# Moving the gathers of the second block in the first unit of an expert stage

**Profile.** The page is one execution under the profiler, slowest core; times in us unless marked ns, Lnnn a source line. Parts: engine busy times, 40 slices in busy tenths (PEclk is TensorE's granted clock), DMA queues, the critical chain, the costliest instruction groups (busy, mean ns, idle before and its releaser), DMA issues.

```text
span 503.8 us, 9827 instructions
## 1 busy us (share of the span) xinstructions
PE 432.0 (86%) x4075; PEld 325.4 (65%) x4075; DVE 228.9 (45%) x608; ACT 166.3 (33%) x317; POOL 100.0 (20%) x92
## 2 busy tenths in 40 slices
PE   1679999999999999899998999999946948568873
PEld 0349999986987877699997756666523525233531
DVE  1342260436676895477537545645450503304013
ACT  4045533464566647514447111211110101100013
POOL 3005998454344050000800000000000000000000
PEclk9959999999999999999999999999996978789988
DMA  7997986523928888795997669999999999999972
GB/s 281 412 346 216 350 263 187 167 85 105 393 89 292 290 339 335 259 392 197 420 420 318 228 263 383 397 392 411 420 423 420 420 420 423 419 421 421 411 287 88
DMA packets 54596, 161.22 MB, mean 320 GB/s; under 512 B 5801, under 2 KB 31506, under 8 KB 42770
## 3 DMA queue, kind: packets, MB, share of 16 engines
q1 hardware_dynamic: 53984, 159.96, 83.4%
q10 hardware_dynamic: 498, 0.55, 0.3%
q0 software_dynamic: 64, 0.02, 0.0%
HBM read 159.47 MB, written 1.05 MB: 319 GB/s over the span
## 4 chain that ended last, share of the span: by engine, by line
PE 54%; SPq 23%; DVE 9%; DMA 7%; ACT 4%; issue 2%; DVEq 0%
PE bank L1805 20%; SPq L675 17%; PE bank L2183 8%; DMA ring<-in_w_ada_dram 5%; PE bank L2066 5%; SPq L715 5%; PE bank L2200 4%; ACT probs L917 3%; PE bank L2139 2%; DMA ring<-in_w_expert_down_dram 2%; PE bank L1776 2%; PE bank L2230 2%; PE bank L1906 1%; DVE probs L1307 1%; PE bank L1976 1%
## 5 line engine op out<-in xcount | busy, mean ns | idle before, releaser
L574 POOL TENSOR_TENSOR ring_lo<-ring,whi 128x512 fp32r<-128x512 f32 x72 | 95.8, 1364 | 150.7 <-ACT whi L815 150.7
L2183 PE MATMUL bank<-ring,xgT 128*32 128x256 f32 (+1 forms) x480 | 61.6, 449 | 15.4 <-DMA fifth<-in_w_expert_gate_dram 6.4
L2183 PE MATMUL bank<-extra,xgT 128*32 128x256 f32 (+1 forms) x224 | 47.8, 434 | 12.3 <-DMA ring<-in_w_expert_gate_dram 6.3
L815 ACT ACTIVATE whi<-ring 128x2048 fp32r<-128x2048 f32 (+1 forms) x26 | 47.1, 1823 | 21.9 <-DMA ring<-in_w_in_dram 21.9
L2183 PEld LDWEIGHTS bank<-ring,xgT 128*32 128x32 f32 (+1 forms) x480 | 33.3, 134 | 31.2 <-issue 23.1
L1676 DVE SCALAR_TENSOR_TENSOR thg<-thg,bank 128x256 f32<-128x256 f32 x10 | 4.2, 422 | 106.9 <-ACT thg L1040 106.9
L1040 ACT ACTIVATE thg<-bank 128x256 f32<-128x256 f32 x10 | 3.8, 385 | 127.2 <-PE bank L2183 127.2
L1805 PE MATMUL bank<-whi,hThi 128*128 128x256 f32 (+1 forms) x144 | 41.0, 285 | 1.2 <-DVE hTlo L1171 1.2
L1805 PE MATMUL bank<-ring_lo,hThi 128*128 128x256 f32 (+1 forms) x144 | 40.7, 283 | 0.0
L1805 PE MATMUL bank<-whi,hTlo 128*128 128x256 f32 (+1 forms) x144 | 40.6, 282 | 0.0
L2183 PEld LDWEIGHTS bank<-extra,xgT 128*32 128x32 f32 (+1 forms) x224 | 23.8, 130 | 20.4 <-issue 18.1
(11 more groups left out here) (374 smaller groups left out, 1007.3 us busy)
## 6 DMA issues: line engine op xcount, KB each, us to landing
ring<-in_w_ada_dram SPq DMA_DIRECT2D x24, 1024.0 KB, 9.9
ring<-in_w_expert_down_dram SPq DMA_DIRECT2D x17, 1024.0 KB, 18.0
ring<-in_w_expert_up_dram SPq DMA_DIRECT2D x17, 1024.0 KB, 11.6
ring<-in_w_in_dram SPq DMA_DIRECT2D x16, 1024.0 KB, 11.2
ring<-in_w_expert_gate_dram SPq DMA_DIRECT2D x13, 1024.0 KB, 17.1
extra<-in_w_expert_gate_dram SPq DMA_DIRECT2D x7, 1024.0 KB, 13.8
extra<-in_w_expert_up_dram SPq DMA_DIRECT2D x7, 1024.0 KB, 13.0
early<-in_w_expert_gate_dram SPq DMA_DIRECT2D x6, 1024.0 KB, 11.2
```

Source lines behind the costliest of these rows:

```text
L574: ins = eng.tensor_tensor(lo[:, w], chunk(kind, n)[:, w], hi[:, w].bitcast(F32), ALU.subtract)
L815: act.activation(split_part(kind, n)[0][:, w], chunk(kind, n)[:, w], ACT.Copy).then_inc(first_hi if half == 0 else whi_ready, 1)
L2183: ins = pe.matmul(bank[2 + pb][rows_of, part * FF:(part + 1) * FF], xgT[d % 2][:, k, pb * P + j * width:pb * P + (j + 1) * width], home_of ...
```

**Starting point.**

| what | value |
|---|---|
| time, median of 3 runs | 504.96 us (504.47 to 505.56) |
| the profiled execution: its time, its span | 505.56 us, 503.8 us |
| PE busy | 432.0 us, 86% of the span |
| chain that ended last | PE 54%, the DMA queue's issue (SPq) 23%, DVE 9%, DMA 7% |
| gate and up products, from `ring` (L2183) | 480, mean 449 ns |
| down products, from `ring` (L2200) | 152, mean 596 ns |
| moved by DMA | 161.22 MB, mean 320 GB/s |

**Computes.**

```python
def hier_moe(h, ...):                      # h: (1, 256, 1024)
    ...                                    # router: top group, then its top 2 of 8 experts -> comb (256, 32)
    for e in range(N_EXPERTS):             # 32
        ye = (jax.nn.silu(hf @ w_expert_gate[e]) * (hf @ w_expert_up[e])) @ w_expert_down[e]
        out = out + comb[:, e:e + 1] * ye
```

**Patch.** In unit 0 alone, the two gather steps of block 1 no longer stand around the turn of the activations. They come after the down products of unit 0 and ahead of the gate products of unit 1. All other units keep their order.

```diff
                         if 0 < u <= TAIL:
                             scatter(r * TAIL + u - 1, 1 - pb, 0, first=(u == 1 and not late))
-                        if d + 1 < BLOCKS:
+                        if d + 1 < BLOCKS and u > 0:
                             gather(d + 1, 2 * pb, r)
                         if 0 < u <= TAIL:
                             scatter(r * TAIL + u - 1, 1 - pb, 1)
                         pe.wait_ge(a_ready, done_before + 1)
                         for t in range(2):
                             ins = pe.transpose(bank[2 + pb][:, t * P:(t + 1) * P], act_rows[:, t * P:(t + 1) * P], ident[:, :])
                         ins.then_inc(turned, 1)
-                        if d + 1 < BLOCKS:
+                        if d + 1 < BLOCKS and u > 0:
                             gather(d + 1, 2 * pb + 1, r)
                         if u <= TAIL:
                             pe.wait_ge(aT_ready, done_before + 1)
                             down(u, r)
+                        if u == 0:
+                            gather(1, 0, r)
+                            gather(1, 1, r)
```

**After the run.** Change in run time: +0.55%.

The changed kernel is slower. Over 22 runs of each kernel, the changed one had a median of 509.62 us (507.16 to 513.31) and the kernel before 507.13 us (504.30 to 509.97). The ratio is 1.0055, with a 95% interval of 1.0036 to 1.0075, so it costs 1.8 to 3.8 us, at best 2.8 us. The three runs that stand ahead of the prediction, with their median of 504.96 us, were low by 2.2 us against those 22; the ratio is free of that.

The account below looks back on a forecast made before the run. The prediction took TensorE as the bound where the change acts, with the DMA queue taking over at 359.36 us. It summed 504.96 + 1.5 = 506.4 us, with a range of 505.2 to 507.3 us.

Parts of the forecast that it names:

- TensorE bounds the expert stage until about 360 us and the DMA queue from there on: From unit 0's gathers the chain runs through TensorE's products without a break until 359.36 us, where the DMA queue takes over.
- Both waits for VectorE come open, and the down products start 0.45 us earlier: In unit 0 TensorE idles for `act_rows` and `aT`; down products start at about 289.6 instead of 290.05 us.
- The down products take 3.58 us: Unit 0's down products, 290.05 to 293.63 us before, were to run from about 289.6 to 293.2 us.
- The moved gathers cost 0.95 us each: Back to back behind unit 0's down products, each gather step takes 0.95 us, so unit 1 begins at about 295.1 us.
- The delay reaches the end, as the homes that later transfers need are freed later: Frees behind unit 1 move by 1.5 us, so the queue's last pause ends that much later; bytes and rate stay.
- The rival, that the queue's backlog swallows the delay and the time is 504.6 us: Backlog sets the full-rate stretch's start, two homes refill 0.45 us earlier: 504.6 us; chance of within 0.2% was 0.27.
- The absolute time: Whole kernel: 506.4 us, from a baseline of 504.96 us plus 1.5 us.
- the forecast 1.5 us: Unit 1 begins at about 295.1 us instead of 293.63 us, and the kernel ends 1.5 us later.

**Why the prediction was right in direction and wrong in size.**

The main cause: with the gathers moved behind the down products, TensorE sat idle twice, for 0.88 and 0.52 us, where it had worked before. That work then had to be done later, which cost 1.8 us. Right after the two pauses the granted clock of TensorE was at half over most of the down products, in both profiles of the changed kernel, which cost another 1.7 to 1.8 us there. That the pauses bring this fall is likely and not proven, and how many of the unprofiled executions had it is not known. The two shares add up to 3.5 us in the profiles; over 22 runs of each kernel the ratio was 1.0055 (1.0036 to 1.0075), 2.8 us on a median of 507.13 us. The forecast was 1.5 us and 506.4 us; measured was 509.62 us.

- **TensorE bounds the expert stage until about 360 us and the DMA queue from there on.** Right. The chain hands over at 359.36 us before and at 364.92 us after. Counted from the first turn of `pick` in unit 0 to the last 64 gate and up products before that, the changed kernel needs 72.41 us and the kernel before 68.89 us.
- **Both waits for VectorE come open, and the down products start 0.45 us earlier.** Right. TensorE waited 0.9 us for `act_rows` and 0.5 us for `aT`, where the kernel before waited for neither. The down products start 2.60 us behind the first turn of `pick`, before 3.02 us: 0.42 us earlier.
- **The down products take 3.58 us.** This is the step that failed: the forecast carried the length over from the kernel before and had no term for the clock. They took 5.35 us in two profiles of the changed kernel, because the granted clock was 0.50 over most of them, which is the lower of the engine's two levels, 1.2 instead of 2.4 GHz. With three and two small filler products in the waits and nothing else altered, the clock stayed at 1.00, the down products took 3.65 us, and the kernel took 508.33 us (1.0035 of before, 1.0009 to 1.0061, which overlaps the unfilled kernel's interval). The Trainium skill says on the page "TensorE: Matmul & The Clock Gate", section "What's actually happening", that a hardware block sets the clock, at full or half rate, by how busy the engine has been. The traces agree on the two levels: 1.00 and 0.50 in windows that hold no change. In "Why this matters for your kernels" the same page warns of idle gaps much longer than these. By that rule the clock would have held over the down products; here it was 0.50 behind gaps of 0.88 and 0.52 us in both profiles.
- **The moved gathers cost 0.95 us each.** Slightly small. Behind the down products the two took 2.11 us instead of 1.90 us, and unit 1's first 64 gate and up products, which now follow them, took 7.06 us instead of 6.91 us. The down products, at full clock, took 3.65 us instead of 3.58 us. With the waits filled, TensorE needed 70.70 us from the first turn of `pick` to those last 64 products, and before 68.89 us, so the order costs 1.81 us, not 1.5 us.
- **The delay reaches the end, as the homes that later transfers need are freed later.** Right as far as the times can tell. The traces show the homes: the queue issued the piece behind its last wait of over 7 us at 340.36 us before and at 345.92 us after, 3.53 us later when both are counted from the first turn of `pick`, and 1.82 us later with the waits filled. The reading that the transfers run at full rate from 334 us on was not exact: they moved 391 GB/s from 342 to 346 us before, and 342 GB/s from 346 to 350 us after. In the profiles of five variants and of the changed kernel, TensorE reached those last products before the queue takes over later than before by 0.88, 0.93, 1.81, 1.83, 2.81 and 3.52 us. Their ratios, taken of about 507 us, are 0.8, 1.6, 1.8, 2.7 and 2.7 us, and for the changed kernel 2.8 us in one set of runs and 3.7 us in another, each uncertain by 1.0 to 1.5 us. The rival, that the queue's backlog swallows the delay and the time is 504.6 us, did not occur.
- **The absolute time** missed by 3.2 us, of which 2.2 us lie in the baseline: three runs with a median of 504.96 us stood for a kernel whose median over 22 runs is 507.13 us. (The forecast's own sum, 504.96 + 1.5, is 506.46 us.) The other 1.0 us lies in the effect, which the ratio puts at 2.8 us (1.8 to 3.8) where 1.5 us was forecast (the medians differ by 2.5 us, the ratio gives 2.8 us). On the median of 507.13 us the forecast 1.5 us would have given 508.6 us, so the stated range of 505.2 to 507.3 us would have been missed by the baseline alone. And 2.8 us is more than the 2.3 us that the range allowed above its own baseline.

Is it the pauses that make the clock fall, or chance? The fall over the down products came in both profiles of the changed kernel and in none of the five profiles where at least one of the two waits was filled, nor in that of the kernel before. Those five are: both filled to size, both filled with too much, only the second filled, only the second gather step moved (one pause of 0.52 us), and both steps put between the turn and the down products (one pause of 0.87 us). If two falls were dealt at random to eight profiles, they would hit just these two in 1 of 28 cases. That speaks for the pauses, on one profile for each variant.

But the same traces show that the pauses are not the whole rule. Falls come without them: at 135 to 140 us the clock was 0.56 to 0.66 in five of the eight profiles, where the last pause before it was 0.50 us long and over 5 us back, and in the kernel with both steps between the turn and the down products it was 0.51 from 266 to 269 us though TensorE had been busy without a pause since 250 us. And pauses come without a fall. In all eight profiles TensorE is idle for 1.42 us between 210 and 215 us, and just ahead of the expert stage for about 0.35 and 0.97 us with 0.74 us of products between them, and the clock behind both places is 1.00. From the kernel before:

```profile
274.38 0.74 PE L2127 MATMUL bank<-pick,x1lo 128*128 128x256 f32 x4 [0.35 <-DVE x1lo L1504]
276.09 0.47 PE L2139 MATMUL bank<-pick,x1hi 128*128 128x256 f32 x2 [0.97 <-ACT xgT L1025]
```

So what sets this place apart from those stays open, and so does whether the fall there goes by the number of pauses or by their sum of 1.40 us. The unprofiled executions do not settle it. The kernel with only the second wait filled took 1.0053 of before (1.0026 to 1.0079), more than its profile accounts for. The mean granted clock of a whole execution was on average 0.942 and 0.943 in two sets of the changed kernel, 0.943 with both waits filled to size and 0.945 before. One such fall lowers it by about 0.003 (an estimate: 1.7 us lost in 509 us), and each average is uncertain by about 0.001.

**What to carry to other kernels.**

Work that stands in front of a wait may be there to fill it. Moving it behind costs its own length, less the time by which the work behind the wait starts earlier (here 2.11 less 0.42 us, and 0.07 us more for the down products). The trace before shows no wait at that place, so look for the producer's end (`act_rows`, `aT`) and compare it with the waiter's start. When a change opens pauses on TensorE at full clock, price the next few microseconds of products at the lower clock too, as the top of the range. If such work has to be moved, a few filler products in the waits may keep the clock, as they did here in the profiles of both sizes. Size them from the trace: here a 128x128 filler in float32 was two records and took twice the time that had been set for it.

**What the runs showed of the hardware that was not expected.**

The granted clock of TensorE fell from 1.00 to 0.50 after two idle gaps of only 0.88 and 0.52 us with 0.45 us of transposes between them. In the changed kernel's profile the engine had not been idle from 278.12 us until the first gap, 12 us, and it was busy all the while the clock was low. The fall did not come at the same product each time: in one profile it came about 1 us after the down products had begun, in the other with the first of them, and the down products took 5.35 us in both.

The granted clock also fell where TensorE had not paused at all for 15 us (0.51 from 266 to 269 us in one profile), and it held at 1.00 behind a single pause of 1.42 us and behind a pair of 0.35 and 0.97 us in all eight profiles. At one place of unchanged code it was low in five profiles of eight. The two profiles in which it was lowest there (0.56 and 0.58) are those in which unit 0 starts last, at 288.99 and 288.84 us against 286.96 to 287.70 us in the others, so such falls are one source of the spread from run to run.
